# First expert layer of a two-layer diffusion backbone: the next round's first weight chunk is multiplied ahead of this round's down product

## The edit

Only the first expert layer changes (`last` is false there): in the second, `X_HALVES` is (0, 1), `GU_EARLY` is empty, and the order is written out as it was. In the first:

- both halves of the next x are turned first, half 1 ahead of half 0, and then the hidden rows;
- then chunk 4 of gate-up(n + 1) is multiplied, and only then down(n); the other 7 chunks follow down(n);
- the waits for the weights of round n + 1 (`gu_in`) and for its PSUM bank stand ahead of chunk 4, so ahead of down(n); the early chunk needs half 1 of x alone (`xb_ready`), and `xa_ready` is waited for ahead of the other seven;
- VectorE copies the turned hidden rows before half 0 of the next x;
- a gather waits for the half of x that is now turned last.

```diff
+        X_HALVES = (0, 1) if last else (1, 0)
+        x_end_turned = xb_turned if last else xa_turned
+        GU_EARLY = () if last else (KD // 2,)
+        GU_REST = tuple(k for k in range(KD) if k not in GU_EARLY)
...
-                pool.wait_ge(xb_turned, n - XS + 1)
+                pool.wait_ge(x_end_turned, n - XS + 1)
...
-        def pe_gate_up(pe, n):
-            for q in plan.begins(n):
-                pe.wait_ge(gu_in[q % GU], 32 * (q // GU) + 32)
-            pe.wait_ge(xa_ready, n + 1)
+        def pe_gate_up(pe, n, chunks):
+            begins = chunks[0] == (GU_EARLY + GU_REST)[0]
+            if begins:
+                for q in plan.begins(n):
+                    pe.wait_ge(gu_in[q % GU], 32 * (q // GU) + 32)
+                if last and n >= 1:
+                    pe.wait_ge(hid_ready, n)
+                elif n >= 2:
+                    pe.wait_ge(hid_ready, n - 1)
+            if min(chunks) < KD // 2:
+                pe.wait_ge(xa_ready, n + 1)
             pe.wait_ge(xb_ready, n + 1)
-            if last and n >= 1:
-                pe.wait_ge(hid_ready, n)
-            elif n >= 2:
-                pe.wait_ge(hid_ready, n - 1)
-            for k in range(KD):
+            for k in chunks:
...
-            mm.then_inc(gu_ready, 1)
+            if chunks[-1] == KD - 1:
+                mm.then_inc(gu_ready, 1)
...
-                    if n + 1 < R:
+                    if last and n + 1 < R:
                         dve_take_x(dve, n + 1)
                     dve_take_hidden(dve, n)
+                    if not last and n + 1 < R:
+                        dve_take_x(dve, n + 1)
...
+                if GU_EARLY:
+                    pe_gate_up(pe, 0, GU_EARLY)
                 for n in range(R):
-                    pe_gate_up(pe, n)
+                    pe_gate_up(pe, n, GU_REST)
...
                     if n + 1 < R:
-                        pe_turn(pe, n + 1, 0)
+                        for half in X_HALVES:
+                            pe_turn(pe, n + 1, half)
                     pe_turn_hidden(pe, n)
-                    if last:
-                        pe_down(pe, n, 0)
                     if n + 1 < R:
-                        pe_turn(pe, n + 1, 1)
-                    for half in range(1 if last else 0, 2):
+                        pe_gate_up(pe, n + 1, GU_EARLY)
+                    for half in range(2):
                         pe_down(pe, n, half)
```

More of the change, by code:

```diff
@@ L1798, in pe_turn @@
             s = n % XS
-            if half == 0:
+            if half == X_HALVES[0]:
                 pe.wait_ge(gathered[s], 16 * (n // XS) + 16)
@@ L1837, in pe_gate_up @@
                     mm = nc.tensor.matmul(core.ps[lo:lo + width, gu_bank(n), :], xT[:, n % 2, k, lo:lo + width], w[:, k],
-                                          start=k == 0, stop=k == KD - 1, skip_group_check=True, tile_position=(0, lo))
-            mm.then_inc(gu_ready, 1)
+                                          start=begins and k == chunks[0], stop=k == KD - 1, skip_group_check=True,
+                                          tile_position=(0, lo))
+            if chunks[-1] == KD - 1:
+                mm.then_inc(gu_ready, 1)
         def act_silu(act, n):
@@ L2401, in _ @@
                         pe.wait_ge(sh_scaled, NT - 1)
-                        pe_turn(pe, 0, 0)
-                        pe_turn(pe, 0, 1)
+                        for half in X_HALVES:
+                            pe_turn(pe, 0, half)
                     pe_shared_down(pe, i)
@@ L2425, in _ @@
                         pe_info(pe, n // BATCH + 1)
+                    if last:
+                        if n + 1 < R:
+                            pe_turn(pe, n + 1, 0)
+                        pe_turn_hidden(pe, n)
+                        pe_down(pe, n, 0)
+                        if n + 1 < R:
+                            pe_turn(pe, n + 1, 1)
+                        pe_down(pe, n, 1)
+                        continue
                     if n + 1 < R:
-                        pe_turn(pe, n + 1, 0)
+                        for half in X_HALVES:
+                            pe_turn(pe, n + 1, half)
                     pe_turn_hidden(pe, n)
-                    if last:
-                        pe_down(pe, n, 0)
                     if n + 1 < R:
-                        pe_turn(pe, n + 1, 1)
-                    for half in range(1 if last else 0, 2):
+                        pe_gate_up(pe, n + 1, GU_EARLY)
+                    for half in range(2):
                         pe_down(pe, n, half)
```

## What the kernel has to compute

```python
def moe_ffn(h, router_w, router_bias, w_gate, w_up, w_down, sh_gate, sh_up, sh_down):
    scores = jax.nn.sigmoid(h @ router_w)
    _, idx = lax.top_k(scores + router_bias, TOP_K)          # 8 of 64
    ...
    def expert_block(args):                                   # tokens of one expert
        tok, e = args
        xb = h_pad[tok]
        hid = jax.nn.silu(xb @ w_gate[e]) * (xb @ w_up[e])    # 1024 -> 256
        return hid @ w_down[e]                                # 256 -> 1024
    ...
    shared = (jax.nn.silu(h @ sh_gate) * (h @ sh_up)) @ sh_down
    return routed + shared
```

## The kernel as it stood

| | us |
|---|---|
| median of 3 runs | 1808.82 |
| lowest, highest | 1808.39, 1821.38 |
| span of the profiled execution | 1813.1 |

### Its profile

One profiled execution on the slowest core, in us unless ns is written; L12 is line 12 of the kernel. 1 busy time (PEld: TensorE's weight loads), 2 busy tenths in 40 slices (PEclk: granted clock), 3 DMA queues, 4 the chain that ended last, 5 costly groups with the idle time before them and its releaser, 6 DMA issues. The chain is left out here.

```text
span 1813.1 us, 23097 instructions
## 1 busy us (share of the span) xinstructions
PE 1652.8 (91%) x8503; PEld 735.9 (41%) x8503; DVE 577.6 (32%) x1357; ACT 299.1 (16%) x679; POOL 205.4 (11%) x197
## 2 busy tenths in 40 slices
PE   5999998999999998999998699989799999988798
PEld 3544444454434333343433344454333333333232
DVE  3041775364212122222211452475322222212112
ACT  2001442230111111111111121173000000000001
POOL 0300442001111111111110000030000000000000
PEclk8999999989999999999999799999899999999999
DMA  9523993055999999999999952203998999999994
GB/s 346 164 77 119 353 320 100 34 236 206 418 400 409 419 415 403 404 408 401 415 412 407 367 219 81 105 1 106 410 414 344 420 418 403 418 419 419 418 410 203
DMA packets 127265, 563.94 MB, mean 311 GB/s; under 512 B 17738, under 2 KB 23321, under 8 KB 77104
## 3 DMA queue, kind: packets, MB, share of 16 engines
q1 hardware_dynamic: 108768, 515.40, 71.2%
q0 software_dynamic: 17248, 43.62, 6.4%
q10 hardware_dynamic: 1136, 3.43, 0.5%
HBM read 553.10 MB, written 26.83 MB: 320 GB/s over the span
## 5 line engine op out<-in xcount | busy, mean ns | idle before, releaser
L1837 PE MATMUL ps<-wb,pool 128*32 128x512 f32 (+2 forms) x2608 | 485.4, 597 | 17.3 <-issue 17.3
L1837 PEld LDWEIGHTS ps<-wb,pool 128*32 128x32 f32 (+2 forms) x2608 | 158.9, 124 | 304.3 <-issue 304.1
L1851 DVE TENSOR_TENSOR ffn_hid<-ffn_sg,ps 128x256 f32<-128x256 f32 x71 | 29.9, 421 | 536.4 <-ACT ffn_sg L1845 536.4
L1881 PE MATMUL ps<-pool,ffn_hidT 128*32 128x512 f32 (+2 forms) x584 | 164.8, 598 | 21.8 <-DVE ffn_hidT L1866 11.4
L1881 PE MATMUL ps<-hT,ffn_hidT 128*32 128x512 f32 (+2 forms) x680 | 156.5, 597 | 18.0 <-DVE ffn_hidT L1866 13.9
L1744 POOL DMA_INDIRECT pool<-h_rows,ffn_index x71 | 72.5, 1021 | 624.5 <-DVE ffn_index L1794 311.0
L2546 PE MATMUL ps<-wb,hT 128*128 128x512 f32 x320 | 140.0, 598 | 2.7 <-issue 1.6
L1845 ACT ACTIVATE ffn_sg<-ps 128x256 f32<-128x256 f32 x71 | 27.3, 384 | 548.0 <-PE ps L1837 548.0
L1881 PE MATMUL ps<-sh_wd,ffn_hidT 128*32 128x512 f32 (+2 forms) x272 | 100.3, 597 | 4.6 <-DVE ffn_hidT L1866 2.6
L1807 PEld LDWEIGHTS ps<-const,pool 128*128 128x128 f32 x568 | 77.4, 194 | 65.8 <-issue 62.5
L1908 PE MATMUL ps<-x_res,rw 128*128 128x512 f32 x224 | 103.5, 603 | 0.0
(11 more groups left out here) (336 smaller groups left out, 1767.6 us busy)
## 6 DMA issues: line engine op xcount, KB each, us to landing
wb<-in_expert_w_gate_dram SPq DMA_DIRECT2D x108, 1024.0 KB, 12.6
wb<-in_expert_w_up_dram SPq DMA_DIRECT2D x108, 1024.0 KB, 18.4
pool<-in_expert_w_down_dram SPq DMA_DIRECT2D x52, 1024.0 KB, 19.3
hT<-in_expert_w_down_dram SPq DMA_DIRECT2D x52, 1024.0 KB, 17.4
wb<-in_ada_w_dram SPq DMA_DIRECT2D x24, 2048.0 KB, 11.0
sh_wd<-in_expert_w_down_dram SPq DMA_DIRECT2D x24, 1024.0 KB, 19.4
wb<-in_diff_w_in_dram SPq DMA_DIRECT2D x6, 2048.0 KB, 17.5
mix_yr<-y_rows SPq DMA_DIRECT2D x6, 2048.0 KB, 15.7
```

Source lines behind the costliest of these rows:

```text
L1837: mm = nc.tensor.matmul(core.ps[lo:lo + width, gu_bank(n), :], xT[:, n % 2, k, lo:lo + width], w[:, k], start=k == 0, stop=k == KD - 1, sk ...
L1881: mm = nc.tensor.matmul(core.ps[lo:lo + width, down_bank(half), :], hidT[:, n % 2, k, lo:lo + width], wd_at(q % DR, half, k), start=k == 0 ...
```

## Timing with the edit

About level: a run takes 0.50% more time than it did.

The changed kernel takes 1819.05 us, median of 20 runs (1813.10 to 1827.72), against 1810.01 us for 20 runs of the kernel before (1805.66 to 1821.38). The ratio is 1.0050, with a 95% interval of 1.0038 to 1.0061: 9 us slower, where 3 had been forecast (1812, from 1808.8). It is inside the range of 1803 to 1820 by 1 us, and outside the 1810 to 1814 that had most of the chance. The profiled execution took 1815.54 us with a span of 1813.8, so the two spans (1813.1 in the earlier trace rows) hide the difference. They hide it because the work ahead of the first expert layer's rounds ends at another time in each execution. So I measure the layer by itself, from the end of gate-up(0) to the end of down(42).

The account below looks back on a forecast made before the run. The slowest DMA engines were taken to pace the weight landings, so TensorE's saving becomes waiting. Last-round order +3.5 us, read-back -0.5: +3.0 on 1808.8 gives 1811.8, said as 1812; range 1803 to 1820.

Parts of the forecast that it names:

- (a): First expert layer: waits at hidden turn and down vanish, about 0.7 us per unbound round, 29 us over 42 rounds.
- (b): One more tile-width change at some 30 of 42 round boundaries, 0.14 us each: 4 us off the gain.
- (c): Wait for next weights stands ahead of down(n): a round bound by weights ends gate-up 3.5 us later relative to the landing.
- The walk: Step-by-step count after a landing: early chunk 0.9, down 3.45 to 3.6, seven chunks 6.2, ending 10.6 us behind it.
- (d): Slots come free later, 0.7 to 2.7 us at the DMA dips; counted as 0, bounds 0 to 14 to 20 us.
- rival 3: Late slot releases starve the slow DMA engines too: +14 to +20 us on top of 3, 1826 to 1832; chance 0.08.
- (e): Gathers waiting for half 0 and the new order of VectorE's copies cost nothing.
- Rival 1: TensorE sets the pace and landings move forward as slots free earlier: 1784 us; chance 0.05.
- Rival 2: The six DMA dips close, taking 5 us off the landings, while the earlier wait costs 3.0: 1807 us; chance 0.17.
- some starving: Case between the forecast of fixed landings (1810 to 1814) and the rival of starved slow DMA engines; chance 0.05.

Follow-up runs that it names:

- lighter loads: Both kernels with half of each first-layer gate and up matrix unloaded from the fifth expert on: 1795.88 us (before) and 1774.68 us (changed).
- The wait alone: Kernel before, with only TensorE's wait for the next round's weights moved ahead of down(n): 1820.98 us against 1810.84, ratio 1.0068.
- Kept busy: Changed kernel plus four extra matmuls ahead of the early wait where the next round begins two experts: 1818.92 us, ratio 1.0054; again 1818.62.
- unbound only: Changed kernel with the early chunk only where the next round begins at most one new expert: 1812.45 us, ratio 1.0008.

## Afterwards

### Why the prediction was right in kind and short in size

**(a) Shorter rounds: right.** Turns of x 1.16 us, hidden turn at once, no wait at down. A gain of 25 us was forecast if loads weren't in the way, 29 less 4 for (b), the one more change of tile width; with lighter loads it was 21.3. Of (b) alone there is no run (the plan has 32 such boundaries, 4.5 us by its own price).

**(c) The wait stands earlier: right, at full clock.** A bound round then ends its gate-up 10.6 us after the landing: 990.1 - 979.5 in round 42, and the same in rounds 13, 31, 35 and 41. The walk said 10.6. In rounds with a stretch at 0.50 it is more: 12.3 in rounds 8 and 20, 13.2 in round 2. The waits were to sum to 25 to 35 us and sum to 30.1. The wait alone gives the whole loss, and the early chunk held back in bound rounds gives none. One thing in the reasoning was too simple: the +3.4 doesn't hang on the last boundary alone, as the run without the early chunk there shows; lateness is handed on from one bound round to the next.

**(d) "I take nothing for it: landings stay where they are": the step that failed.** They moved by 5.2 us (5.4 and 6.2 in the other two profiles). Two things had been put wrong.

First, the 6.8 us of work left at 688.74 was used for all dips in the sum, although rival 3 says that it may be 4 to 5 elsewhere. At the first dip, where the kernel before issues the gate matrix at 506.95, 5.1 us were left. Second, the delay of that release was put at 0.7 to 2.7 us, by rounds at full clock. It was 67.7 - 63.9 = 3.8: round 2 waits 3.79 us and then runs its chunk and down at half clock. The table shows where it tips. Kept busy, gate-up(5) ends 1.7 to 1.8 us late, inside my 0.7 to 2.7, and the weights of round 7 land at 74.8 to 75.4, within 0.4 us of before: there the step holds. In the three profiles of the changed kernel it ends 3.8 to 4.4 us late, and they land 2.1 to 2.8 us late; with the wait alone it is 4.8 and 3.1. Without the early chunk at 1 to 2 it ends early, and they land in time. What I can't explain is why the load queued ahead of it, too, lands earlier than before (67.1 us after gate-up(0) instead of 69.8), which empties the queue further than the delay alone. It belongs to the early wait, for it shows in every profile with that wait at round 2 (67.1 to 68.2), and with the early chunk left out there it is 69.4.

The lost 2.1 us are half won back by round 20 (+1.0), and more is lost later: +3.5 at round 31, +5.2 at round 42. The wait alone goes the same way, +2.7 and +4.9, with the clock at 1.00 all the time from 457.8 us on; so these later losses need no half clock. Between rounds 31 and 42 every kernel with the wait ahead of down in bound rounds loses 1.2 to 2.6 us, kept busy or not (144.0 us before, 145.2 to 146.6 then); "unbound only" loses nothing. Which dips do it stays open.

**(e) and the sum.** The sum was +3.5 for the order and -0.5 for the read-back, with landings unmoved. Measured: +3.4 for the order, +5.2 for the landings, 8.6 in all against 8.5 in the layer. The last scatter is issued 997.44 - 434.59 = 562.9 us after gate-up(0) instead of 554.3, +8.5 where +3.5 was said. The read-back follows it by 4.5 us instead of 6.2: 1.7 less, not 0.5. Nothing of that 1.7 is seen at the end, since what lies behind the layer takes 817.9 us instead of 818.0; where it goes stays open. The term that was mis-sized is (d): 0 where it was 5.2, within its bounds of 0 to 20.

**The half clock** stood nowhere in the sum. In two pairs of traces it is 2.4 and 3.0 us of the layer, in the medians it isn't seen. The wait alone shows that the loss comes without it too. Still, a forecast that turns 9.8 us of short waits into 30 should have asked for it. The Trainium skill, "TensorE: Matmul & The Clock Gate", HAM oscillation — how this bites in real kernels, tells of a kernel whose matmuls run at half rate after each wait for DMA; the trace here agrees in kind, behind six of its fourteen waits in front of gate-up.

**The rivals.** Rival 1 (TensorE sets the pace, 1784) is what the lighter loads show, and only they. Rival 2 (the dips close) had it the wrong way round: they deepened. Rival 3 had the right mechanism, "from the point where a delay passes the work they have left", and the right place to look; it was priced at 14 to 20 us by letting every dip pass on all of its delay, and 5 were passed on. By the prediction's own signs it is this rival that shows: the last weights land 5.2 us later (987 on the clock of the profile before, where over 985 was the sign), with dips at 0.60 and 0.64.

**How much of the hit is luck.** The median lies in the range because the range allowed a few us for the runs, not because the sum was near: of the 9 us, 3 were in it. The result is the case "some starving" between the forecast and rival 3, which had a chance of 0.05. What was right for its reason is that the change doesn't pay, since the time it saves on TensorE becomes waits for weights.

### What to carry to other kernels

Where two resources are both near full, a wait put earlier on one of them isn't neutral: everything now queued behind it, here down(n), is added to each bound round, and the next loads' slots come free by that much later. Before taking such a delay as hidden, read the work left in the queue at the tightest release, not at a typical one, and allow for a half clock behind the longer waits, as a second term and not as the main one. To see whether an order saves engine time at all, run both orders with less to load.

### What the runs showed of the hardware

- TensorE's granted clock fell from 1.00 to 0.50 (2.4 to 1.2 GHz) in the middle of a layer that is otherwise busy: during a wait of 3.79 us, and within 1.0 us of the end of waits of 3.21, 3.22, 2.44, 2.81 and 2.71 us; in the run with the early chunk where it can't bind also behind 2.31 and 2.06. Two waits of 2.67 and 2.69 us were not followed by it, nor the one of 2.30 with extra matmuls ahead or the one of 2.04 in the kernel before. So the length of the wait alone doesn't tell the two kinds apart. Windows at two of them:

```profile
743.60:747.00 3.40, 3.40 (x12) 1.16 (x10) 0.00 (x0) 0.00 (x0) 0.00 (x0) 0.50 1.01 417
914.20:917.70 3.50, 3.50 (x10) 0.92 (x10) 0.00 (x0) 0.00 (x0) 0.00 (x0) 0.51 1.01 413
```

- It shows in the runs' mean granted clock: 0.9795 for the kernel before (mean of 29 runs), 0.972 for the changed one (20 runs), 0.979 for both rounds of the kept-busy one. Between kernels this mean is no sign of the time: kept busy and changed have equal medians. Among the runs of one kernel it goes with it: the seven fastest runs of the changed kernel have 1815.4 us at 0.974 in the mean, the seven slowest 1824.9 at 0.970. Which of the two makes the other isn't shown.
- A queue that seems full can be empty a few us later: the DMA share is 1.01 over most of the layer, and still, where a release came 3.8 us later and the load ahead of it had landed 2.7 us sooner, the share was 0.60 over 5 us and 155 GB/s, against 0.83 and 312 at the same dip before.
